# A 16-column projection dealt to the four column quarters of TensorE

## The edit

The eight matmuls of the decay projection are dealt by slice to four groups of 32 output partitions (slice k goes to group k mod 4), two slices accumulating in each group. Each takes 32 columns of weights, of which the 16 behind its own are whatever lies next in `wlr` (the last one takes 16). The four partial sums are copied out as 128 rows. The gate matrix is loaded four times, at partitions 0, 32, 64 and 96, over zeros written once by GpSimd; its contraction then runs over 128 rows and adds the four partial sums, and the zero rows cancel the extra columns.

```diff
--- before.py
+++ after.py
@@ -121,7 +121,7 @@
 
 
 PLAN = plan()
-SMALL_LOADS = 14
+SMALL_LOADS = 17
 
 
 IDLE = {"first LayerNorm": 6, "second tile": 1, "router": 2, "first P": 1, "hidden": 4, "second LayerNorm": 6}
@@ -156,7 +156,7 @@
         ATm = sb("ATm", [128, T, GH, 128])
         krp = sb("krp", [128, T, 2, 128])
         wlr = sb("wlr", [128, K, LR])
-        wgg = sb("wgg", [LR, GH * DK])
+        wgg = sb("wgg", [128, GH * DK])
         gnorm = sb("gnorm", [128, DV])
 
         vec = sb("vec", [65, 128])
@@ -242,7 +242,7 @@
         ln0rows = S[0:16, oK:oK + 128]
         yT = {"a": yaT, "b": ybT, "c": ycT}
         junk = v2(oE, 8, 128)
-        glrT = za[0:LR, 0, :]
+        glrT = za[:, 0, :]
         gmask_f = qk[:, 0, 0:128]
 
         used[0] = 0
@@ -290,6 +290,7 @@
         pre = [sem("first_x0"), sem("first_x1")]
         pre_pos, pre_vec = sem("first_positions"), sem("first_vec")
         ln0_full, lnT_ready, xfinal = sem("ln0_full"), sem("lnT_ready"), sem("x_final")
+        wgg_zero = sem("wgg_zero")
         inv_ready = sem("inv_ready")
         consts, ident_ready = sem("consts"), sem("ident_ready")
         dve_chain, act_chain = sem("dve_chain"), sem("act_chain")
@@ -427,7 +428,10 @@
                 sp.wait_ge(x_ready, 6 * L + 1)
                 sp.dma_start(wlr[:, :, :], a["w_in"][L:L + 1, :, C_LR:C_LR + LR]
                                .rearrange("l (k p) n -> p (l k) n", p=128)).then_inc(small, 16)
-                sp.dma_start(wgg[:, :], a["w_gla_gate"][L:L + 1, :, :].rearrange("l r n -> (l r) n")).then_inc(small, 16)
+                sp.wait_ge(wgg_zero, 1)
+                for j in range(4):
+                    sp.dma_start(wgg[32 * j:32 * j + LR, :], a["w_gla_gate"][L:L + 1, :, :]
+                                 .rearrange("l r n -> (l r) n")).then_inc(small, 16)
                 sp.dma_start(gnorm[:, :], a["gla_norm_g"][L:L + 1, :].to_broadcast([128, DV])).then_inc(small, 16)
                 sp.dma_start(vec[0:12, :], a["w_conv"][L:L + 1, :, :].rearrange("l k (t p) -> (l k t) p", p=128)).then_inc(small, 16)
                 sp.dma_start(vec[12:14, :], a["b_gla_gate"][L:L + 1, :].rearrange("l (t p) -> (l t) p", p=128)).then_inc(small, 16)
@@ -547,6 +551,7 @@
             pool.wait_ge(pool_chain, 1)
             pool.affine_select(out=ident[:, :], in_=ident[:, :], compare_op=ALU.not_equal, fill=1.0, base=0,
                                pattern=[[-1, 128]], channel_multiplier=1).then_inc(ident_ready, 1)
+            pool.memset(wgg[:, :], 0.0).then_inc(wgg_zero, 1)
             for i in range(ROPE // 2):
                 ins = pool.memset(inv[:, i:i + 1], float(np.float32(1.0) / np.float32(10000.0) ** (np.float32(2 * i) / np.float32(ROPE))))
             ins.then_inc(inv_ready, 1)
@@ -714,8 +719,11 @@
                 start_job("vecT", L)
                 end_job("vecT", pe.transpose(pair("vecT")[:, 0:65], vec[:, :], ident[0:65, 0:65]))
                 start_job("glr", L)
+                wl = wlr.rearrange("p k n -> p (k n)")
                 for k in range(K):
-                    ins = mm(pair("glr")[0:LR, 0:SEQ], wlr[:, k, :], xT[:, k, :], start=(k == 0), stop=(k == K - 1))
+                    j, n = k % 4, (LR if k == K - 1 else 32)
+                    ins = mm(pair("glr")[32 * j:32 * j + n, 0:SEQ], wl[:, LR * k:LR * k + n], xT[:, k, :],
+                             start=(k < 4), stop=(k >= 4))
                     if k == 0:
                         flush(ins)
                 end_job("glr", ins)
@@ -1163,7 +1171,7 @@
                 ins = act.copy(qk[:, 2:4, :].rearrange("p a n -> p (a n)"), half("gqk", 1))
                 done("gqk", ins)
                 once(act, "lat_squares", L)
-                copy_out("glr", L, glrT, pair("glr")[0:LR, 0:SEQ])
+                copy_out("glr", L, glrT, pair("glr")[:, 0:SEQ])
 
                 once(act, "zabs_ready", L)
                 link(act.activation(za, za, ACT.Exp, scale=-1.0))
```

## The computation

```
h = x @ w_in[i]                      # one column group of it: g_lr, 16 columns
log_a = log_sigmoid(g_lr @ w_gla_gate[i] + b_gla_gate[i]) / 16   # w_gla_gate[i]: 16 x 256
y_b = gla_chunked(gq, gk, gv, log_a, g_r, gla_norm_g[i])
```

## Baseline

| | |
|---|---|
| time, median of 3 | 1629.67 us |
| profiled execution: its own time, its span | 1628.16 us, 1626.4 us |
| TensorE busy (PE) | 1354.2 us, 83% of the span |
| VectorE, ScalarE, GpSimd busy | 301.2, 268.0, 24.0 us |
| HBM traffic | 501.73 MB read, 309 GB/s over the span |
| chain that ended last | PE 58%, DMA 34%, ACT 3%, DVE 3% |
| granted TensorE clock, mean | 0.941 |

### Its profile

The page is one execution under the profiler, slowest core; times in us unless marked ns, Lnnn a source line. Parts: engine busy times, 40 slices in busy tenths (PEclk is TensorE's granted clock), DMA queues, the critical chain, the costliest instruction groups (busy, mean ns, idle before and its releaser), DMA issues.

```text
span 1626.4 us, 22628 instructions
## 1 busy us (share of the span) xinstructions
PE 1354.2 (83%) x9343; PEld 869.5 (53%) x9343; DVE 301.2 (19%) x715; ACT 268.0 (16%) x432; POOL 24.0 (1%) x90
## 2 busy tenths in 40 slices
PE   7999999888676676768999999998867677677687
PEld 3688887545343343334456888865534334344343
DVE  3232011510000000000532220115000000000025
ACT  1311100221121111110213110003211111121011
POOL 2000000000000000000000000000000000000000
PEclk9999999999899898889999999999989889889899
DMA  9542456369999999999774334723999999999990
GB/s 315 189 155 104 156 226 265 154 255 423 427 424 424 426 425 423 426 423 418 282 265 155 104 130 155 310 104 156 403 423 425 425 424 425 426 424 424 423 413 31
DMA packets 105020, 503.59 MB, mean 310 GB/s; under 512 B 15058, under 2 KB 18052, under 8 KB 54916
## 3 DMA queue, kind: packets, MB, share of 16 engines
q1 hardware_dynamic: 104228, 500.70, 76.2%
q10 hardware_dynamic: 736, 2.11, 0.4%
HBM read 501.73 MB, written 1.05 MB: 309 GB/s over the span
## 4 chain that ended last, share of the span: by engine, by line
PE 58%; DMA 34%; ACT 3%; DVE 3%; issue 1%; SPq 1%; ACTq 0%; POOLq 0%; POOL 0%; DVEq 0%
DMA ring<-in_w_down 32%; PE ps L617 17%; PE ps L1035 11%; PE ps L687 6%; PE ps L924 5%; PE ps L632 5%; PE ps L1045 3%; PE ps L1014 3%; ACT scratch L1255 2%; DMA x<-in_w_up 2%; PE ps L1001 1%; SPq L485 1%; PE ps L1082 1%; PE ps L659 1%; PE ps L670 1%
## 5 line engine op out<-in xcount | busy, mean ns | idle before, releaser
L617 PE MATMUL ps<-xT,ring 128*128 128x256 f32 x1280 | 279.2, 379 | 0.0
L1035 PE MATMUL ps<-ring,scratch 128*32 128x512 f32 x1024 | 173.1, 837 | 110.1 <-DMA ring<-in_w_down 106.1
L617 PEld LDWEIGHTS ps<-xT,ring 128*128 128x128 f32 x1280 | 242.8, 190 | 33.6 <-issue 1.0
L1014 PE MATMUL ps<-ring,scratch 128*32 128x256 f32 x2048 | 176.4, 383 | 27.6 <-DMA x<-in_w_up 14.7
L1014 PE MATMUL ps<-scratch 128*32 128x256 f32 x1792 | 173.7, 380 | 21.0 <-DVE scratch L1694 13.7
L1035 PEld LDWEIGHTS ps<-ring,scratch 128*32 128x32 f32 x1024 | 44.9, 147 | 216.9 <-issue 215.5
L1045 PE MATMUL ps<-scratch 128*128 128x512 f32 x256 | 118.4, 605 | 36.9 <-ACT scratch L1255 36.9
L1014 PEld LDWEIGHTS ps<-ring,scratch 128*32 128x32 f32 x2048 | 99.0, 111 | 70.3 <-issue 37.3
L1001 PEld LDWEIGHTS ps<-scratch,xT 128*128 128x128 f32 x1024 | 122.2, 196 | 25.7 <-issue 23.8
L1001 PE MATMUL ps<-scratch,xT 128*128 128x128 f32 x1024 | 123.0, 280 | 9.1 <-issue 8.8
L1014 PEld LDWEIGHTS ps<-scratch 128*32 128x32 f32 x1792 | 100.7, 110 | 55.7 <-issue 27.0
(11 more groups left out here) (253 smaller groups left out, 921.4 us busy)
## 6 DMA issues: line engine op xcount, KB each, us to landing
ring<-in_w_down SPq DMA_DIRECT2D x128, 1024.0 KB, 18.1
scratch<-in_w_gate SPq DMA_DIRECT2D x80, 1024.0 KB, 24.0
ring<-in_w_up SPq DMA_DIRECT2D x80, 1024.0 KB, 26.7
ring<-in_w_in SPq DMA_DIRECT2D x48, 1024.0 KB, 7.3
ring<-in_w_gate SPq DMA_DIRECT2D x48, 1024.0 KB, 24.9
scratch<-in_w_up SPq DMA_DIRECT2D x32, 1024.0 KB, 25.8
x<-in_w_up SPq DMA_DIRECT2D x16, 1024.0 KB, 25.9
ring<-in_w_br SPq DMA_DIRECT2D x12, 1024.0 KB, 5.1
```

Of the source, the lines that this page charges most:

```text
L617: ins = mm(out[:, m * SEQ:m * SEQ + SEQ], w[k // per][:, k % per, m * 128:m * 128 + 128], rhs[:, k, :], start=(k == 0), stop=(k == nk - 1))
L1014: ins = mm(ps[32 * j:32 * j + 32, 2, i * 256:i * 256 + 256], xgT[:, k, 32 * j:32 * j + 32], w[j][:, k, :], start=(k == 0), stop=(k == K - 1))
L1035: ins = mm(ps[32 * j:32 * j + 32, n, :], hT[:, c, 32 * j:32 * j + 32], w[j][:, c, n * 512:n * 512 + 512], start=(c == 0), stop=(c == 1))
```

## A guess before measuring

TensorE was taken to bound the projections and weight traffic the expert stage; 2 x 2.55 = 5.1 us off 1629.7 gave 1624.6. The stated prediction was 1624.7 us, 8 in 10 between 1622.8 and 1627.8.

## On the chip

About level: a run takes 0.32% less time than it did.

The kernel takes 1624.21 us (median of 8 runs, 1622.05 to 1624.99) against 1629.24 us before on the same chips (8 runs, 1626.56 to 1631.79). The ratio is 0.9968, with a 95% interval of 0.9958 to 0.9978: about 5 us less. The profiled execution after took 1623.55 us, with a span of 1621.8 us.

A forecast was written before the change was run, and what follows sets the result against it.

The forecast's parts named there:

- The rate, taken from the expert matmuls: Decay projection: at the gate expert matmuls' 56 ns each, its 16 records take 0.90 us instead of 3.63 us.
- The saving of 2.55 us per layer: Decay projection's copy on ScalarE: starts at 61.3 us instead of 63.87, 2.55 us earlier per layer.
- The contraction over 128 rows: Gate's contraction after the decay copy: streams the same columns over 128 rows, so it does not grow.
- ScalarE, busy with the copy before: Ahead of the decay copy: ScalarE ends its previous copy at 61.27 us, so the decay copy can start at 61.3.
- All of it kept to the end: Everything behind the projection hangs on its chain, so both layers' gain is kept: 2 x 2.55 = 5.1 us.
- weight slots coming free earlier by what TensorE gained: Expert stage: slots feeding it come free earlier by the same amount, 2.55 us per layer, so the gain is kept.
- The way to a slower time: Three more gate loads on SyncE cost 4.96 us each, starving TensorE: about 1631.5 us; slower by over 0.2%: 0.06.

## Afterwards

### Why the prediction was right, and where a term was off

**Main cause.** The decay projection's matmuls run side by side because they lie in different column quarters (groups of 32 output partitions): 16 records in 1.07 us where they took 3.63 us, once in each of the two layers, on the chain that sets the end. That took the kernel from 1629.2 to 1624.2 us. With the old placement and everything else of the change left in, the kernel took 1631.1 us (ratio to before 1.0009) and the records 3.63 us. With the new 32-column matmuls all sent to one quarter they took 3.64 us and the kernel 1629.1 us (ratio 1.0001). The Trainium skill, "TensorEngine Tiling (Array Packing)", Theoretical Speedup, gives up to 4 times where a dimension is 32 or less (here the columns of weights); here it is 3.4 times (3.63 over 1.07), with the last records' tail in it.

**The rate, taken from the expert matmuls (56 ns a record, 0.90 us for 16).** It held: with the tail, the 0.16 us by which the last records outlast a step of 0.22 us, it was 1.07 us. The rate was known because the kernel already ran the same shape in another stage.

**The saving of 2.55 us per layer.** The copy came 2.53 us sooner: it started 3.72 us after the first matmul before, and 1.19 us after it now. The whole stretch from the start of the projection ahead (`gqk`) to the start of the next projection of that kind (`ab`) shortened from 43.10 to 40.44 us, by 2.66 us, in both layers alike. The difference of 0.13 us is a term that the forecast did not have, next.

**The contraction over 128 rows, which the forecast held to cost no more than over 16.** It did not grow, 1.13 us with 16 rows and with 128. But what follows it got shorter. Behind a contraction of 16, 32 or 64 rows the next weight loads sat idle for 0.33 us; behind one of 128 rows they did not, and the value projection starts 2.06 us after the contraction's start and not 2.21. That gives 0.15 us, of which the step from the copy to the contraction took back 0.02. The Trainium skill, "TensorEngine Tiling (Array Packing)", Key Properties, says that a change of tiling mode drains the engine; by that rule the wider contraction saves a drain, and the traces agree (0.33 us of idle at 16, 32 and 64 rows, none at 128), though no run separates that reason from another.

**ScalarE, busy with the copy before, as what would set the start of the decay copy.** This step was a little off. The forecast had ScalarE free 1.12 us after the first matmul and so setting the start. With half of the projection left out the copy started at 1.01 us, against 1.19 us in the changed kernel: in that run ScalarE took up the decay copy 0.11 us before the record of the copy ahead ended, and in the changed kernel TensorE still sets the start, by under 0.2 us. It cost the sum nothing because both limits lie so close together.

**All of it kept to the end.** Two times 2.66 is 5.32 us; the medians differ by 5.0 us, and the interval of the ratio allows 3.6 to 6.8 us. So little or nothing was swallowed in the stages bound by weight loads (at most 1.7 us by that interval). The reason that the forecast gave, weight slots coming free earlier by what TensorE gained, fits this and was not tested by itself. That forecast and result lie within 0.5 us of each other is partly luck: the interval is 3 us wide, and the forecast started from a median of three runs (1629.7 us) where eight gave 1629.2. (The forecast's own sum comes to 1624.6, its last line says 1624.7.) With the change in the first layer alone the kernel took 1627.8 us (ratio 0.9989, 0.9979 to 0.9999), less than half way, though its interval holds the half. The 1.3 us by which the profiled execution after is ahead even before the changed matmuls is no part of it: the 12 filler records that keep TensorE busy ahead of the first transposes took 6.9 us there and in one of six experiments, and 7.7 to 8.0 us in the profile before and the other five, with the same program.

**The way to a slower time: each load of the gate matrix costs SyncE 5 us.** It did not happen. The first of the four took 5.0 us in the first layer and 5.2 in the second and the other three about 0.42 us each, and in the first layer the next weights were issued 0.5 us later than before (23.53 against 23.01 us), ahead of a need at 45 us. That the 5 us come from the 64 KB in small pieces issued just before is the likeliest reading; no run took those away.

### What to carry to other kernels

A chain of narrow float32 matmuls (16 or 32 columns of weights) whose result the next engine waits for is worth dealing to the four column quarters, if the sum over the quarters can be had for nothing, as here by a contraction that follows anyway and streams the same columns with 128 rows as with 16. Take the rate from a place in the same profile where quarters already work side by side, and check which engine is free to take the result sooner: here ScalarE's earlier copy leaves only 0.17 us a layer beyond this change. For changes of a few microseconds compare the length of the stretch between two landmarks, which repeated to 0.01 us, while the rest of the kernel wandered by up to 5 us.

### What the runs showed of the hardware that was not expected

- Order in the queue matters less than placement, up to a point. With slices in the order 0, 4, 1, 5, 2, 6, 3, 7, so that pairs in one quarter follow each other, 16 records took 1.09 us; strictly one after the other within the queue they would have needed about 3.2 us (12 steps of 0.22 us, three changes of quarter of 0.06 us and the last record's 0.38 us). The Trainium skill, "TensorE: Matmul & The Clock Gate", Part 3, says that matmuls start and end strictly in the order of the queue; 1.09 us does not fit that, nor does the record of the last slice that started 0.18 to 0.20 us ahead of three records before it in the queue, and the measurement decides. In two quarters with blocks of eight records each, the overlap was only four records deep: 2.81 us.
- A contraction over fewer than 128 rows left 0.33 us of idle in front of the next full-height weight load (16, 32 and 64 rows alike), and made the next job start 0.15 us later than one over 128 rows.
